# Final norm of a hybrid decoder step: gain folded into the output matmul, and one VectorE sum moved

## What was changed

Two things. (a) At the end: the copies of x times the gain on ScalarE are left out with their buffers; VectorE writes eight diagonal matrices of the gain once, during the second FFN's down products, and TensorE multiplies x by them, a plain f32 matmul where there was a transpose. The first column sums move ahead of tiles 0 and 1, and the second half of tile 5 ahead of the last column sums. (b) In `first_chunk`, in both FFNs: VectorE makes the D and B sums of chunk 2's up weights (`sums_24(f, 2, UP)`) behind the low parts of D, B and C of gate, no longer ahead of them.

```diff
--- before.py
+++ after.py
@@ -50,7 +50,6 @@
 CH = SEQ // P
 
 Y_MID = (1, 3, 5)
-Y_RANGES = ((0, 2 * P), (2 * P, 5 * P), (5 * P, T))
 YT = D_SSM // P
 WINDOWS = (2, 4, 8, 16)
 PBUF = 15
@@ -150,9 +149,7 @@
         sq = sb("sq", "MID", 0, [P, KT, TN])
         wtmp = sb("wtmp", "MID", 15360, [P, TN])
         sqs = sb("sqs", "MID", 11264, [P, T])
-        yg_a = sb("yg_a", "HL", 25344, [P, KT, 2 * P])
-        yg_b = sb("yg_b", "MID", 15488, [P, KT, 3 * P])
-        yg_c = [sb("yg_c0", "WH", 0, [P, KH, T - 5 * P]), sb("yg_c1", "WL", 0, [P, KH, T - 5 * P])]
+        diagg = sb("diagg", "MID", 15488, [P, KT, P])
         xr = sb("xr", "X", 0, [P, KT, T], F32R)
         h_raw = sb("h_raw", "HH", 0, [P, KT, T])
         l_raw = sb("l_raw", "HL", 0, [P, KT, T])
@@ -1409,34 +1406,20 @@
                 hi_unit(U_IN, 2, 0)
                 hi_unit(U_IN, 3, 0)
 
-            def y_gain(r, k):
-
-                a, b = Y_RANGES[r]
-                dst = yg_c[k // KH][:, k % KH, :] if r == 2 else (yg_a, yg_b)[r][:, k, :]
-                eng.activation(dst, x[:, k, a:b], ACT.Copy, scale=par[:, GFIN + k:GFIN + k + 1]).then_inc(x_dg, 1)
-
             def last_rows():
 
-                eng.wait_ge(s_act11, 16 * 2 * CHUNKS)
-                eng.wait_ge(s_act, 48 * 2 * CHUNKS)
                 for n in range(2):
                     eng.wait_ge(f_x, F_X2 + added(1, n, KT - 1))
                     eng.wait_ge(n_sum, N_END + n)
                     eng.activation(sq[:, :, :], x[:, :, cols(n)], ACT.Square).then_inc(n_sq, 1)
-                    for k in range(KT):
-                        y_gain(n, k)
                 y_out(0)
                 y_out(1)
                 eng.wait_ge(n_sum, N_END + 2)
                 for k in range(KT):
                     eng.wait_ge(f_x, F_X2 + added(1, 2, k))
                     eng.activation(sq[:, k, :], x[:, k, cols(2)], ACT.Square).then_inc(n_sq, 1)
-                    if k < 5:
-                        y_gain(2, k)
                     if k in Y_MID:
                         y_out(2 + Y_MID.index(k))
-                for k in range(5, KT):
-                    y_gain(2, k)
                 for t in range(5, 9):
                     y_out(t)
 
@@ -2128,9 +2111,9 @@
                 for step in (take_21, take_12):
                     for t in range(2):
                         step(f, 1, UP, t)
-                sums_24(f, 2, UP)
                 for kind in "DBC":
                     g_low(f, 2, kind, GATE)
+                sums_24(f, 2, UP)
                 for kind in "DB":
                     g_low(f, 2, kind, UP)
 
@@ -2897,6 +2880,10 @@
             with eng.Fori(2, LAST) as i:
                 strassen_chunk(1, i)
             closing(1)
+            eng.wait_ge(s_act11, 16 * 2 * CHUNKS)
+            eng.wait_ge(s_act, 48 * 2 * CHUNKS)
+            for k in range(KT):
+                eng.tensor_scalar(diagg[:, k, :], ident[:, :], par[:, GFIN + k:GFIN + k + 1], None, ALU.mult).then_inc(x_dg, 1)
             closing_loop(1)
 
             def y_out(t):
@@ -3724,21 +3711,21 @@
             def y_half(t, h):
 
                 M = P if t < 8 else NS
-                r = 0 if t < 2 else 1 if t < 5 else 2
-                eng.wait_ge(x_dg, DG_END + KT * r + 4 * h + 4)
+                if t >= 5:
+                    eng.wait_ge(f_x, FXB[1] + 24 * CHUNKS - (4 if h == 0 else 0))
                 if 2 <= t < 7:
                     eng.wait_ge(y_c[h], t - 1)
                 if t == 8 and h == 1:
                     eng.wait_ge(n_ms, N_END + 2)
-                a = t * P - Y_RANGES[r][0]
-                src = yg_c[h] if r == 2 else (yg_a, yg_b)[r][:, 4 * h:4 * h + 4, :]
                 for k in range(4):
-                    mm = eng.transpose(bank[y_banks(t)[h]][0:M, k * P:(k + 1) * P], src[:, k, a:a + M], ident[:, :])
+                    mm = eng.matmul(bank[y_banks(t)[h]][0:M, k * P:(k + 1) * P], x[:, 4 * h + k, t * P:t * P + M],
+                                    diagg[:, 4 * h + k, :], start=True, stop=True)
                 mm.then_inc(y_t, 1)
 
             def y_turn(t):
 
                 if t == 0:
+                    eng.wait_ge(x_dg, DG_END + KT)
                     eng.wait_ge(g_mix, mixed(1, LAST, "12", UP, 1))
                 if t == 1:
                     eng.wait_ge(g_mix, mixed(1, LAST, "12", UP, 1))
@@ -3761,16 +3748,16 @@
             pair_down(1, 0)
             pair_down(1, 1)
             ffn_down(1, LAST - 1, 1, 2)
+            eng.wait_ge(n_sum, N_END + 2)
+            y_stat(0)
             y_turn(0)
             y_turn(1)
-            eng.wait_ge(n_sum, N_END + 2)
-            y_stat(0)
             ffn_down(1, LAST, 0, 2, between=y_between)
             y_half(5, 0)
             y_half(6, 0)
+            y_half(5, 1)
             eng.wait_ge(n_sum, N_END + 2 + KT - 1)
             y_stat(1)
-            y_half(5, 1)
             y_half(6, 1)
             for t in (7, 8):
                 y_turn(t)
```

## The computation

```python
def rmsnorm(x, g):
    xf = x.astype(jnp.float32)
    y = xf * lax.rsqrt(jnp.mean(xf * xf, axis=-1, keepdims=True) + EPS)
    return (y * g.astype(jnp.float32)).astype(x.dtype)

def swiglu(h, w_gate, w_up, w_down):
    return (jax.nn.silu(h @ w_gate) * (h @ w_up)) @ w_down

    x = x + 0.5 * swiglu(rmsnorm(x, g_ffn1), w1_gate, w1_up, w1_down)   # D_FF = 2816
    ...
    x = x + 0.5 * swiglu(rmsnorm(x, g_ffn2), w2_gate, w2_up, w2_down)
    ...
    y_prompt = rmsnorm(hp, g_final)
    y_sample = rmsnorm(hs, g_final)
```

## Where the time went without the edit

| | |
|---|---|
| median of 3 runs | 2237.52 us (2237.43 to 2242.62) |
| the profiled execution, its own time | 2242.62 us |
| its span in the trace | 2240.9 us |
| TensorE busy | 2210.0 us, 99% |
| VectorE busy | 1390.2 us, 62% |
| ScalarE busy | 690.1 us, 31% |
| GpSimd busy | 323.8 us, 14% |
| TensorE idle until ScalarE's p_gate copy | 4.5 us in two waits of 2.2 |
| granted TensorE clock over the span | 0.993 |

### Its profile

How to read it: one execution, slowest core, us unless ns; L and a number is a source line. 1 busy time by engine, 2 the same in 40 slices (tenths; PEclk the granted TensorE clock), 3 DMA queues, 4 the chain that set the end, 5 groups by cost and what they waited for, 6 DMA issues and landing times.

```text
span 2240.9 us, 40921 instructions
## 1 busy us (share of the span) xinstructions
PE 2210.0 (99%) x15972; PEld 2147.0 (96%) x15972; DVE 1390.2 (62%) x2568; ACT 690.1 (31%) x1131; POOL 323.8 (14%) x320
## 2 busy tenths in 40 slices
PE   8999999999999999999999999999999999999998
PEld 8999999999999999986899988999999999999998
DVE  6866655646667775466977335258755665556665
ACT  5332232222123332246624134124223222211124
POOL 2010110123221000012400000000111011133230
PEclk9999999999999999999999999999999999999999
DMA  7232131253323221057533323522313123152221
GB/s 232 66 98 71 60 110 57 72 182 109 111 76 128 71 59 39 22 183 240 175 110 119 132 95 135 169 81 80 94 57 109 62 64 107 57 208 104 86 76 78
DMA packets 222561, 234.37 MB, mean 105 GB/s; under 512 B 8963, under 2 KB 179729, under 8 KB 222185
## 3 DMA queue, kind: packets, MB, share of 16 engines
q1 hardware_dynamic: 222449, 232.83, 31.9%
HBM read 180.42 MB, written 52.48 MB: 104 GB/s over the span
## 4 chain that ended last, share of the span: by engine, by line
PE 58%; DVE 5%; ACT 1%; issue 1%; DMA 0%; DVEq 0%; ACTq 0%
PE bank L2958 17%; PE bank L2960 17%; PE bank L2959 17%; PE bank L3616 1%; PE bank L3628 1%; DVE dec L2517 1%; PE bank L3648 1%; PE bank L3445 1%; DVE cea L2529 1%; DVE w_lo L1813 0%; PE bank L3637 0%; PE bank L3670 0%; PE bank L3658 0%; PE bank L3434 0%; DVE xs L2537 0%
## 5 line engine op out<-in xcount | busy, mean ns | idle before, releaser
L2958 PE MATMUL bank<-h_hi,w_hi 128*128 128x352 f32 (+1 forms) x3392 | 1051.1, 310 | 7.3 <-ACT p_gate L1267 4.5
L2959 PE MATMUL bank<-h_lo,w_hi 128*128 128x352 f32 (+1 forms) x3392 | 1042.5, 307 | 0.0
L2960 PE MATMUL bank<-h_hi,w_lo 128*128 128x352 f32 (+1 forms) x3392 | 1042.3, 307 | 0.0
L2958 PEld LDWEIGHTS bank<-h_hi,w_hi 128*128 128x128 f32 x3392 | 639.3, 188 | 9.3 <-ACT p_gate L1267 4.9
L2959 PEld LDWEIGHTS bank<-h_lo,w_hi 128*128 128x128 f32 x3392 | 640.3, 189 | 0.0
L2960 PEld LDWEIGHTS bank<-h_hi,w_lo 128*128 128x128 f32 x3392 | 639.0, 188 | 0.0
L2152 DVE SCALAR_TENSOR_TENSOR x<-bank,x 128x352 f32<-128x352 f32 x448 | 227.2, 521 | 130.1 <-PE bank L2960 129.2
L1889 DVE TENSOR_TENSOR w_lo<-w_raw,w_hi 128x1024 fp32r<-128x1024 f32 x120 | 153.5, 1293 | 68.4 <-ACT w_hi L1217 68.4
L2959 PE MATMUL bank<-xr,w_hi 128*128 128x264 f32 x640 | 181.8, 284 | 0.0
L2958 PE MATMUL bank<-xr,w_hi 128*128 128x264 f32 x640 | 181.5, 284 | 0.1
L2960 PE MATMUL bank<-xr,w_lo 128*128 128x264 f32 x640 | 181.5, 284 | 0.0
(11 more groups left out here) (416 smaller groups left out, 2877.2 us busy)
## 6 DMA issues: line engine op xcount, KB each, us to landing
act_keep<-act SPq DMA_DIRECT2D x88, 264.0 KB, 2.0
w_raw<-in_w_gate_dram SPq DMA_DIRECT2D x44, 512.0 KB, 5.3
w_raw<-in_w_up_dram SPq DMA_DIRECT2D x44, 512.0 KB, 5.9
w_raw<-in_w_down_dram SPq DMA_DIRECT2D x44, 512.0 KB, 3.5
h_raw<-act_keep SPq DMA_DIRECT2D x24, 528.0 KB, 4.6
l_raw<-act_keep SPq DMA_DIRECT2D x20, 528.0 KB, 5.3
w_raw<-in_w_in_dram SPq DMA_DIRECT2D x18, 512.0 KB, 4.3
x<-x_keep SPq DMA_DIRECT2D x6, 1408.0 KB, 10.3
```

The source lines that it names most:

```text
L2958: eng.matmul(out, a_hi, b_hi, start=first, stop=False, skip_group_check=onto)
L2959: eng.matmul(out, a_hi, b_lo, start=False, stop=False, skip_group_check=onto)
L2960: return eng.matmul(out, a_lo, b_hi, start=False, stop=last, skip_group_check=onto)
```

## A guess before measuring

TensorE, busy 99% of the span, was taken to bound both places. 6 us at chunk 2 plus 4.6 us at the end made 10.6 us, less a little for the free ScalarE: 2247.5 us, range 2241 to 2253 us.

## Timing with the edit

The edit cost 0.65% of the run time.

The changed kernel takes 2252.89 us (median of four timed executions, 2252.12 to 2256.62) against 2238.6 us for the kernel before beside it: 1.0065 times, interval 1.0049 to 1.0082, or 14.3 us slower. The profiled execution took 2256.3 us, with a span of 2254.6 us against 2240.9.

The account below looks back on a forecast made before the run.

Parts of the forecast that it names:

- the size of the loss at chunk 2: Start of Strassen chunk 2, once in each FFN: 3 us more TensorE idle each time, 6 us over both FFNs.
- The chain at chunk 2: Chunk 2 start: TensorE idles 2.24 us for ScalarE's p_gate copy, which waited in order for VectorE's second up sum.
- The growth of that wait, 3 us each: Chunk 2 start: three splits ahead of the sum took 3.6 us, partly contention; 3 us more idle each time.
- The clock behind the wait: Chunk 2 restart: TensorE returns at the lower clock; longer idle may lengthen that stretch a little; no size given.
- The price of a matmul, 0.11 us over a transpose: End: a matmul has two records, each costing the same as a transpose's one; forty among the last down products add 4.4 us.
- The end, +4.6 us: Kernel's tail: forty matmuls add 4.4 us, eight half tiles behind hide partly; +4.6 us in all.
- the last 20 matmuls: Behind the last column sums: 4.4 us at full clock against 4.51 for 24 transposes; some 3 us more at lower clock.
- ScalarE's freed time gives a little back: End, without ScalarE's gain copies: the free ScalarE returns a little of the 10.6 us, no size given.
- The way to "not slower": Splits slip into VectorE time the sum waits for anyway, and clock stays up through the tail: about 2239 us.
- Its other half: Tail: TensorE's unbroken stream keeps the clock up; +4.6 us less some 3 us of regained waits.

## Looking back

### Why the prediction was right in direction and short in size

**Main cause.** Of the 14.3 us (2238.6 to 2252.9 us), 9 to 10 come from one reordered pair of VectorE sums (the D and B sums of the up weights) at the start of chunk 2 in both FFNs. Moving them alone in the kernel before cost 10.3 us (2249.69 us); putting them back in the changed kernel gave 8.7 us back (2244.23 us). The rest, 4.8 us, is the end, where 72 transposes became f32 matmuls. **The step that failed** is the size of the loss at chunk 2, put at 6 us over both FFNs: the idle time there grew by 7.1 us, and the slow clock behind it, for which the sum had nothing, cost some 2 to 3 us more.

**The chain at chunk 2: right.** It was said that TensorE's wait there ends with ScalarE's p_gate copy, which stands in ScalarE's order behind the rounding of the up sums, and that three low parts (VectorE's remainders of the rounded gate weights) ahead of the sums lengthen it. TensorE's wait grew from 2.24 to 5.78 us. With ScalarE's copies put ahead of that rounding, and the sums as late as before, the p_gate waits vanished and the kernel took 9.5 us less; with one low part ahead the wait was 3.4 us.

**The growth of that wait, 3 us each: short.** It was 3.54 us. The low parts were taken as 3.6 us from the old trace, with the remark that part of it was contention. But there the longer two ran with GpSimd idle (2.35 us). In the new place they run beside GpSimd's additions, which last until 1605.55, and took 3.46 us, so that the three took 4.48 us from first start to the sums; the sums, out of GpSimd's way now, took 1.40 us and not 2.34. The growth is 4.48 - 0.94 = 3.54 us.

**The clock behind the wait: named, and left out of the sum.** The prediction said that a longer idle may lengthen the slow stretch "a little". In the profiled executions the granted clock was 0.50 for 5.9 us of TensorE's work where it had been for 3.7, another 1.1 us lost in each FFN. Idle and clock together are 2 x (3.54 + 1.1) = 9.3 us where the sum had 6. That is 3.3 of the 4.3 us by which the forecast growth of 10 us missed the measured 14.3.

The size of this clock term is less sure than that of the idle time, as it differs between executions. With the sums moved alone, behind the same waits of 5.8 us, TensorE worked 4.4 and 2.9 us at half clock and not 5.7 and 5.9. In four traces with waits of 2.2 us the slow work of both places together was 7.2, 6.8, 0 and 0 us; in two with waits of 5.8 us it was 11.6 and 7.3. The means differ by 6 us, of which half is lost, so some 3 us by this estimate, and the medians say the same: 10.3 us for the sums alone, less 7.1 us of idle time, leaves 3.2.

The Trainium skill (TensorE: Matmul & The Clock Gate, "HAM oscillation — how this bites in real kernels") describes a TensorE that waits ahead of each burst of matmuls and starts each one throttled to half speed. The trace of the changed kernel agrees at both chunk starts, with a granted clock of 0.50 behind waits of 5.8 us; behind waits of 2.2 us the clock fell at four restarts of eight.

**The price of a matmul, 0.11 us over a transpose: right.** Eight took 1.95 us where eight transposes took 1.03. With plain matmuls by the identity in place of the transposes, and nothing else changed, the time from the first sum of squares to the end grew from 41.8 to 46.0 us and the kernel's by 3.6 us.

The Trainium skill (FP8 and Floating Point Precision, "TensorE Precision Notes") counts a true FP32 product as four passes of high and low halves. No run here counts passes; the traces show two records for each f32 matmul, and one for each transpose.

**The end, +4.6 us: right in size, one of its reasons wrong.** With the sums put back, so that only the end differed from the kernel before, the kernel took 4.8 us more. As foreseen, the four matmuls of tile 5 filled the wait of 1.39 us ahead of the last column sums. The prediction then had the last 20 matmuls add nothing at full clock, for they would take the 4.5 us of the 24 transposes at half clock, and some 3 us at the lower one. They took 4.81 us at full clock, but that was not what counted: from the start of the last column sums to the end of the span it was 10.6 us before, 10.5 in the changed kernel, and 10.6 with 24 f32 matmuls that took 5.70 us. The Newton steps and the output rows filled that time, and all that was added lay ahead of it. Not foreseen was that the early column sums bring a wait of 0.75 us, behind which the clock fell in the changed kernel's trace: 16 matmuls took 5.44 us there and 3.82 us in another trace of the same end.

**ScalarE's freed time gives a little back: not shown.** With the gain copies kept and plain matmuls by the identity for the transposes, the time from the first sum of squares to the end was 46.0 us; without the copies, and with the first column sums in the same place, 46.1. ScalarE was 10 us less busy and the end no shorter: its copies held nothing.

**The way to "not slower"**, that the low parts would slip into time that the sums wait for anyway, did not happen: in the old trace the sums began right behind the instruction before them, so that all that is put ahead of them delays them. Its other half, a clock that stays up through the last matmuls, did come, and won nothing, as the 10.5 us behind the last column sums show.

### What to carry to other kernels

Before work is moved on one engine, ask which other engine's in-order list stands behind what is delayed: here a sum that nobody needed for several products held a copy in ScalarE's list, and that copy held TensorE. Price a moved instruction by what runs beside it in its new place, and add to each new TensorE wait a term for the slow restart behind it: here 1.1 to 1.6 us each beside 3.5 us of added idle time. Before a wait or a slow stretch near the end is priced, see what the last output waits for: here it was not TensorE. Folding a scale into a transpose is no bargain where TensorE is the bottleneck and the scaling engine idles: it doubled the TensorE time of the tile and saved nothing.

### What the runs showed of the hardware

- A wait does not always bring the lower clock. Behind the same 2.2 us wait at chunk 2, in the same code, the granted clock fell to 0.50 in the trace of the kernel before and did not fall in that of the kernel with matmuls by the identity, whose restart at 1.00 reads (windows as above):

```profile
1600.00:1601.00 1.00, 0.27 (x2) 0.27 (x3) 1.00 (x2) 0.96 (x3) 0.00 (x0) 1.00 0.70 270
1601.00:1602.00 1.00, 1.00 (x10) 1.00 (x10) 1.00 (x2) 0.00 (x0) 0.00 (x0) 1.00 0.00 0
...
1604.00:1605.00 1.00, 1.00 (x11) 1.00 (x10) 0.00 (x0) 1.00 (x2) 0.00 (x0) 1.00 0.79 219
```

- Behind waits of 2.2 us it fell at four restarts of eight, each time for 3.4 to 3.7 us of work; behind waits of 5.8 us at four of four, for 2.9 to 5.9 us. Of 25 executions of the kernel before, the four slowest (2242.35 to 2243.3 us) had a mean granted clock of 0.993 or 0.994 and the four fastest (2236.92 to 2237.25) one of 0.996 or 0.997, so that a median of several is needed for effects of 2 us.
- VectorE's low part of 128 x 1024 takes 1.2 us alone; two in a row took 2.35 us, and 3.46 us beside GpSimd's additions, in both FFNs and again with the sums moved alone. With one low part ahead of the sums, the other two ran behind GpSimd's additions once more and took 2.35 us. GpSimd's additions were longer too (2.89 us for two, against 2.37).
